# The down projection of a two-layer hybrid decoder with seven block products in place of eight for part of its blocks

### Which function is being tuned?

```python
def layer(x, pos, attn_fn, ctx_b, ctx_c, ctx_d, h0, p):
    ...
    x = x + rms_norm(mix, p['g_post_mix'])
    hf = rms_norm(x, p['g_pre_ffn'])
    f = (jax.nn.silu(hf @ p['ffn_gate']) * (hf @ p['ffn_up'])) @ p['ffn_down']
    x = x + rms_norm(f, p['g_post_ffn'])
    return x, (k, v, ki, new_b, new_c, new_d, h_new.astype(x.dtype))
```

### What does the change do?

The 11 pairs of hidden chunks are taken in three slabs of 4, 4 and 3 pairs, and the 8 output chunks in four rounds of two. A unit is one slab in one round, an item one block of weights of a unit. In round 0, and for the slab of 3 pairs in each round, a unit still takes eight block products (four items with two halves each). The other six units take seven products on summed weights and on differences of the hidden values (T2, T3, T4). GpSimd and VectorE build those differences in round 0; GpSimd subtracts the token halves of the even hidden chunks already in the gate/up stage. Weights are loaded by unit, in two parts of two transfers, into two sets of buffers. Outputs are put together by VectorE from kept products and banks (`out_piece`). x comes back in two transfers at the end of the projection instead of one at its start. At the end of gate/up, VectorE lowers W22 ahead of the last `out_sum`. The loops over output chunks are unrolled. Two small tiles move into a new tile for the sum of squares, and some semaphores are shared.

```diff
+        W21 = 8
+        SLABS = [(0, 4), (8, 4), (16, 3)]
+        DOWN_UNITS = [(0, 0), (0, 1), (0, 2)] + [(m, slab) for m in range(1, KC // 2) for slab in (2, 0, 1)]
+        SEVEN_UNITS = [d for d, (m, slab) in enumerate(DOWN_UNITS) if m and slab < 2]
+        DOWN_ITEMS = [(d, q) for d in range(len(DOWN_UNITS))
+                      for q in ((W11, S1, S2, W12, S4, S3, W22) if d in SEVEN_UNITS else (W11, W12, W21, W22))]
+        ITEM_AT = {item: i for i, item in enumerate(DOWN_ITEMS)}
+        UNIT_AT = [ITEM_AT[d, W11] for d in range(len(DOWN_UNITS))]
+        ITEM_BLOCK = [4, 0, 1, 3, 2]
+        M1, M2, M3, M4, M5, M6, M7, M8 = 6, 0, 7, 3, 4, 5, 1, 2
+        ROUND_OUT = [0, 4, 12, 20]
...
+        def outs_done(m, kind):
+
+            first = {M1: 2, M2: 2, M3: 2, M7: 4, M8: 4, M4: 4}
+            later = {M6: 1, M1: 2, M2: 2, M3: 4, M7: 5, M8: 7, M5: 7, M4: 8}
+            return ROUND_OUT[m] + (later if m else first)[kind]
...
-                    def down(q, col):
-                        k, n = DOWN_PARTS[q]
-                        src = row(d["ffn_down"], l).rearrange("o (k p) n -> p (o k) n", p=P)[:, k:k + n, bass.ds(col, P)]
-                        sp.dma_start(raw[q][:, 0:n, :], src).then_inc(raw_in[q], 16)
-
-                    for q, up, half in ((0, 0, 0), (2, 0, 1), (1, 1, 0), (3, 1, 1)):
-                        sp.wait_ge(*past(layer, *((weight_lo, 14 * SEVENS - 14 + 7 * up + W22 + 7) if half else
-                                     (products, 14 * SEVENS - 14 + 7 * up + W12 + 7))))
-                        down(q, 0)
-                    sp.wait_ge(*past(layer, products, 14 * SEVENS + W22 + 7))
-                    sp.dma_start(x_flat, x_store).then_inc(x_back, 16)
-                    with sp.Fori(1, KC) as m:
-                        for q in range(4):
-                            sp.wait_ge(*past(layer, part_lo, m * 4 + (DN0 + q - 3)))
-                            down(q, m * P)
...
+                    def down(unit, c):
+
+                        m, slab = DOWN_UNITS[unit]
+                        k, n = SLABS[slab]
+                        src = row(d["ffn_down"], l).rearrange("o (k two p) n -> p (o two) k n", p=P, two=2)
+                        for odd in range(2):
+                            sp.dma_start(raw[unit % 2 + 2 * c][:, 4 * odd:4 * odd + n, :],
+                                         src[:, odd, k // 2:k // 2 + n, (2 * m + c) * P:(2 * m + c + 1) * P])\
+                              .then_inc(raw_in[unit % 2 + 2 * c], 16)
+
+                    for unit, c in ((0, 0), (0, 1), (1, 0), (1, 1)):
+                        sp.wait_ge(*past(layer, *((weight_lo, 14 * SEVENS - 14 + 7 * unit + W22 + 7) if c else
+                                     (products, 14 * SEVENS - 14 + 7 * unit + W12 + 7))))
+                        if (unit, c) == (1, 1):
+                            sp.wait_ge(*past(layer, products, done(SEVENS - 1, 1, S3)))
+                        down(unit, c)
+                    for unit in range(2, len(DOWN_UNITS)):
+                        for c in range(2):
+                            sp.wait_ge(*past(layer, products, item_done(unit - 2, W22 if c else W12)))
+                            down(unit, c)
+                    for half in range(2):
+                        sp.wait_ge(*past(layer, products, item_done(len(DOWN_UNITS) - 2 + half, S2)))
+                        sp.dma_start(x_flat[:, 2 * QUAD * half:2 * QUAD * (half + 1)], x_store[:, 2 * QUAD * half:2 * QUAD * (half + 1)])\
+                          .then_inc(x_back, 16)
...
-                    def down_products(i, c, first=False):
-
-                        pe.wait_ge(*past(layer, down_ready, i * 4 + (2 * c + 2)))
-                        for q, (k, n) in enumerate(DOWN_PARTS):
-                            pe.wait_ge(*past(layer, part_lo, i * 8 + (DN0 + 4 * c + q + 1)))
-                            if first:
-                                pe.wait_ge(*past(layer, hidden_lo, k + n))
-                            split_product(pair(c), q, chunks(hid_hi, FFC), chunks(hid_lo, FFC), range(k, k + n), q == 0, q == 3, k,
-                                          *((d_hi, d_lo) if first and q < 2 else (w_hi, w_lo))).then_inc(down_part, 1)
-
-                    down_products(0, 0, True)
-                    down_products(0, 1)
-                    with pe.Fori(1, KC // 2) as i:
-                        for c in range(2):
-                            down_products(i, c)
-                    sum_added(pair(2), ffn_squares, 2 * (KC - 2), down_ready, 2 * KC + 3)
...
+                    for i, (unit, q) in enumerate(DOWN_ITEMS):
+                        m, slab = DOWN_UNITS[unit]
+                        pe.wait_ge(*past(layer, weight_lo, ITEM0 + i + 1))
+                        if unit not in SEVEN_UNITS:
+                            if q == W11 and m == 0:
+                                pe.wait_ge(*past(layer, hidden_lo, (8, 16, 22)[slab]))
+                            for h, to in enumerate({W11: (M1 if slab < 2 else M2, M3), W12: (M2, M3),
+                                                    W21: (M7 if slab < 2 else M4, M8), W22: (M4, M8)}[q]):
+                                start = q in (W11, W21) and (unit == 0 or m > 0) or unit == 0 and h == 0
+                                if start:
+                                    bank_free(m, to)
+                                last = block_products(i, q, to, hidden_block(slab, q in (W12, W22), h), start)
+                        else:
+                            to = {W11: M1, S1: M5, S2: M6, W12: M2, S4: M3, S3: M7, W22: M4}[q]
+                            if q in (S2, S3, W22):
+                                pe.wait_ge(*past(layer, operand_lo, 7 + 3 * slab + {S2: 1, S3: 2, W22: 3}[q]))
+                                t = {S2: 2, S3: 3, W22: 4}[q]
+                                operands = t_hi[t][slab], t_lo[t][slab]
+                            else:
+                                operands = hidden_block(slab, q in (W12, S4), q in (S1, S4))
+                            start = slab == 0 and to in (M1, M5, M6, M7)
+                            if start and (m > 1 or to in (M1, M7)):
+                                bank_free(m, to)
+                            last = block_products(i, q, to, operands, start)
+                        last.then_inc(products, 1)
...
+                    def item_upper(i):
+
+                        unit, q = DOWN_ITEMS[i]
+                        n = SLABS[DOWN_UNITS[unit][1]][1]
+                        if q in (S1, S2, S3, S4):
+                            act.wait_ge(*past(layer, weight_sums, SUM0 + 4 * SEVEN_UNITS.index(unit) + {S1: 1, S3: 2, S2: 3, S4: 4}[q]))
+                        else:
+                            act.wait_ge(*past(layer, raw_in[unit % 2 + (2 if q in (W21, W22) else 0)],
+                                              16 * (2 + SEVEN_FROM + SEVENS) + 32 * (unit // 2 + 1)))
+                        if i >= 5:
+                            act.wait_ge(*past(layer, products, PRODUCT0 + i - 4))
+                        else:
+                            act.wait_ge(*past(layer, products, 14 * SEVENS + (3, 4, 5, 7, 10)[i]))
+                        act.copy(a_hi[ITEM_BLOCK[i % 5]][:, 0:n, :], down_made_of(unit, q, n)).then_inc(weight_hi, 1)
...
+                    def out_squares(m, h=None):
+
+                        at = ROUND_OUT[m // 2]
+                        done = (2, 4) if m < 2 else (4, 8)
+                        act.wait_ge(*past(layer, outs_read, OUT0 + at + (7 if h == 1 else done[m % 2])))
+                        if m >= 3 and h != 0:
+                            act.wait_ge(*past(layer, added, KC - 2 + m - 2))
+                        to = down_squares[m % 2] if m else sq_sum[:, :]
+                        part = slice(0, T) if h is None else slice(h * HALF, (h + 1) * HALF)
+                        act.activation(to[:, part], u[:, m, part], ACT.Square).then_inc(out_ready, 1)
...
+                    def item_lower(i):
+
+                        unit, q = DOWN_ITEMS[i]
+                        n = SLABS[DOWN_UNITS[unit][1]][1]
+                        dve.wait_ge(*past(layer, weight_hi, ITEM0 + i + 1))
+                        dve.tensor_tensor(down_lo_of(unit, q, n), down_made_of(unit, q, n),
+                                          a_hi[ITEM_BLOCK[i % 5]][:, 0:n, :].bitcast(F32), ALU.subtract).then_inc(weight_lo, 1)
+
+                    def down_sums_123(unit):
+
+                        n, at = SEVEN_UNITS.index(unit), unit % 2
+                        f0, f1 = raw[at], raw[at + 2]
+                        for half in range(2):
+                            dve.wait_ge(*past(layer, raw_in[at + 2 * half], 16 * (2 + SEVEN_FROM + SEVENS) + 32 * (unit // 2 + 1)))
+                        if n:
+                            dve.wait_ge(*past(layer, products, item_done(SEVEN_UNITS[n - 1], S1)))
```

(206 more changed lines are left out.)

70 lines of the change are left out of this document (36 added, 34 removed).

### What did one profiled run look like?

How to read it: one execution, slowest core, us unless ns; L and a number is a source line. 1 busy time by engine, 2 the same in 40 slices (tenths; PEclk the granted TensorE clock), 3 DMA queues, 4 the chain that set the end, 5 groups by cost and what they waited for, 6 DMA issues and landing times.

```text
span 1449.4 us, 29315 instructions
## 1 busy us (share of the span) xinstructions
PE 1369.5 (94%) x11014; PEld 1263.5 (87%) x11014; DVE 1020.9 (70%) x2147; ACT 652.2 (45%) x1202; POOL 156.4 (11%) x126
## 2 busy tenths in 40 slices
PE   6999989998999999999889998899989999999997
PEld 5799874787999999999777997748979999999996
DVE  5699898735899999322377989977269999982223
ACT  4533245444556666322254423445355566662222
POOL 0034222021000000001000432211100000000000
PEclk9999999999999999999979999899989999999998
DMA  7443241221523333433344332322322333334321
GB/s 270 125 126 89 73 103 61 104 72 35 164 85 102 101 103 106 156 95 91 98 164 128 98 88 79 83 76 90 90 94 84 103 101 107 104 105 150 90 84 59
DMA packets 224036, 149.85 MB, mean 103 GB/s; under 512 B 13666, under 2 KB 218954, under 8 KB 222902
## 3 DMA queue, kind: packets, MB, share of 16 engines
q1 hardware_dynamic: 221318, 141.09, 32.6%
q0 software_dynamic: 2624, 7.48, 1.4%
HBM read 128.92 MB, written 16.03 MB: 100 GB/s over the span
## 4 chain that ended last, share of the span: by engine, by line
PE 77%; DVE 18%; issue 2%; ACT 2%; POOL 1%; DMA 1%; SPq 0%; DVEq 0%; ACTq 0%
PE PS L689 28%; PE PS L1157 24%; PE PS L786 8%; DVE arena L1867 2%; PE PS L913 2%; DVE chunk_best L1863 2%; PE PS L1122 1%; DVE side L2032 1%; PE PS L759 1%; PE PS L705 1%; PE PS L761 1%; PE PS L760 1%; PE PS L668 1%; PE PS L723 1%; PE PS L337 1%
## 5 line engine op out<-in xcount | busy, mean ns | idle before, releaser
L1157 PE MATMUL PS<-b_hi,a_hi 128*128 128x260 f32 x1008 | 285.8, 284 | 3.0 <-DVE last_lo L2380 2.2
L1157 PE MATMUL PS<-b_lo,a_hi 128*128 128x260 f32 x1008 | 283.9, 282 | 0.0
L2185 DVE TENSOR_TENSOR w_lo<-ring,w_hi 128x640 fp32r<-128x640 f32 (+2 forms) x88 | 87.5, 994 | 239.1 <-ACT w_hi L1412 239.1
L1157 PEld LDWEIGHTS PS<-b_hi,a_hi 128*128 128x128 f32 x1008 | 189.6, 188 | 4.6 <-DVE last_lo L2380 2.7
L1157 PEld LDWEIGHTS PS<-b_lo,a_hi 128*128 128x128 f32 x1008 | 190.1, 189 | 0.0
L1412 ACT CAST w_hi<-ring 128x1024 fp32r<-128x1024 f32 (+2 forms) x92 | 80.1, 871 | 229.5 <-PE PS L689 227.5
L689 PE MATMUL PS<-hid_hi,w_lo 128*128 128x260 f32 x656 | 132.1, 283 | 0.0
L689 PE MATMUL PS<-hid_hi,w_hi 128*128 128x260 f32 x656 | 132.0, 282 | 0.0
L689 PE MATMUL PS<-hid_lo,w_hi 128*128 128x260 f32 x656 | 131.8, 282 | 0.0
L2540 POOL TENSOR_TENSOR w_lo<-ring,w_hi 128x1024 fp32r<-128x1024 f32 x36 | 86.3, 2400 | 362.6 <-ACT w_hi L1301 362.6
L786 PE MATMUL PS<-u_hi,w_hi 128*128 128x260 f32 x576 | 123.3, 296 | 0.8 <-POOL w_lo L2540 0.4
(11 more groups left out here) (406 smaller groups left out, 3285.8 us busy)
## 6 DMA issues: line engine op xcount, KB each, us to landing
ring<-in_ffn_gate SPq DMA_DIRECT2D x44, 512.0 KB, 3.7
ring<-in_ffn_up SPq DMA_DIRECT2D x44, 512.0 KB, 3.7
ring<-in_w_in SPq DMA_DIRECT2D x36, 512.0 KB, 3.6
ring<-in_ffn_down SPq DMA_DIRECT2D x32, 384.0 KB, 3.4
ring<-in_ffn_down SPq DMA_DIRECT2D x32, 320.0 KB, 3.1
x_store<-x SPq DMA_DIRECT2D x4, 2080.0 KB
x<-x_store SPq DMA_DIRECT2D x4, 2080.0 KB, 8.3
ring<-in_w_out SPq DMA_DIRECT2D x16, 512.0 KB, 4.3
```

The costliest lines, as they stand in the source:

```text
L1157: ins = pe.matmul(bank(ACC[up][to])[:, 0:HALF], w[:, k, :], b[:, k, :], start=(start and k == 0 and w is whi and b is bhi), stop=(k == KC ...
L2185: dve.tensor_tensor(w_lo[part % 2][:, 0:n, :], raw[part % 4][:, 0:n, :], w_hi[part % 2][:, 0:n, :].bitcast(F32), ALU.subtract).then_inc(pa ...
```

### How fast was the old version?

| quantity | value |
|---|---|
| median of three runs | 1450.87 us (1449.97 to 1451.52) |
| the profiled execution, its span | 1449.4 us |
| PE busy | 1369.5 us (94%) |
| PE weight load busy | 1263.5 us (87%) |
| DVE (VectorE) busy | 1020.9 us (70%) |
| ACT (ScalarE) busy | 652.2 us (45%) |
| POOL (GpSimd) busy | 156.4 us (11%) |
| last down projection, 1300 to 1428 us: PE, DVE, ACT, POOL busy | 128.00, 30.18, 32.96, 7.86 us |

### Did it help?

Change in run time: +1.6%.

| | before | after |
|---|---|---|
| median | 1451.19 us (1449.97 to 1452.22, 4 runs) | 1474.24 us (1471.60 to 1481.67, 4 runs) |
| profiled execution, span | 1449.4 us | 1479.9 us |
| PE busy | 1369.5 us (94%) | 1371.2 us (93%) |
| DVE busy | 1020.9 us (70%) | 1167.9 us (79%) |
| ACT busy | 652.2 us (45%) | 682.7 us (46%) |

The ratio after to before is 1.0163 (95% interval 1.0141 to 1.0184): slower by about 23 us. The profiled execution is the longest of the four (1481.67 us), so its own length isn't the median's; where the time goes is read from its stages.

What follows compares the result with a forecast made beforehand. TensorE was taken to bound the down projection. Gains of 17.3 us (removed matmuls) and 1 (entry), less 13.4 (round boundaries) and 0.6 (tail), made 4.3 us gained: 1446.5 us, range 1438 to 1453.

Steps and rivals of the forecast that it cites:

- Removed matmuls: Down projection, rounds 1 to 3: 21 matmuls in place of 24 per seven-product chunk pair, 72 fewer per layer, 17.3 us gained.
- Round boundaries: Down projection: TensorE stands about 2.2 us at each of three per layer while VectorE awaits a load; 13.4 us lost.
- Most hide behind TensorE: Added weight sums, differences and output pieces mostly cost nothing: a seven-product unit lasts 10.1 us, its 11 VectorE passes 7.6.
- The strongest rival that the prediction named: Round 0: VectorE's differences and lowerings wait on GpSimd, 2 us late twice per layer; 8 us, 1454.5 us; slower overall 0.13.
- Small terms: Entry: W22 lowered earlier gains about 0.5 us per layer, 1 in all; tail: output piece before its square loses 0.6.

### Why was the prediction wrong?

The prediction said 1446.5 us, a gain of 4.3 us; the changed kernel took 1474.24 us against 1451.19. The main cause of the difference: while one of GpSimd's eight difference passes per layer runs, at the start of the down projection, VectorE's passes with both inputs in SBUF wait for its end. They take 2.6 to 2.9 us in place of 0.69, TensorE starves for 6.5 us per layer, and its clock falls behind that wait. With only those passes left out, and with them the low parts of the hidden values in the differences, the kernel took 1452.57 us, 21.7 us less; with the passes kept but moved to VectorE and the output pieces moved ahead of the weight sums it took 1436.87 us, 14.1 us under the kernel before (1450.94 us beside those runs).

The profiled executions show the same in the stage alone, from the last product of gate and up to the last matmul (first layer, second layer):

| kernel | down projection |
|---|---|
| before | 126.6, 126.6 us |
| changed | 135.1, 138.4 us |
| changed, output pieces ahead of the weight sums | 128.1, 128.1 us |
| changed, GpSimd's eight passes left out | 124.9, 124.9 us |
| changed, both of these | 117.9, 117.9 us |
| changed, eight passes on VectorE, pieces ahead | 117.9, 117.9 us |

Point by point:

- **Removed matmuls, 17.3 us: right.** With both waits away the down projection's 984 matmuls took 117.9 us in place of 126.6 for 1,056, 8.7 us per layer.
- **Round boundaries, 13.4 us: right.** At each of three boundaries per layer VectorE was to wait for a load and make three sums before it frees TensorE's banks, and TensorE to stand 2.2 us. The trace shows 6.6 and 6.3 us for three boundaries in each layer, 12.9 us together. Moving the pieces ahead of the sums took the kernel from 1474.24 to 1458.06 us, 16.2 us; what of the 3.3 us beyond the waits is the clock and what differs between executions anyway isn't settled.
- **"Most hide behind TensorE": this step failed.** It was argued from VectorE's passes at their usual length in a unit of seven products, and GpSimd's difference passes in round 0 had no term in the sum at all. They cost 21.7 us. Every GpSimd pass with such work waiting on VectorE held up one VectorE pass: at the entry of the second layer three of them (two lowerings and a product of gate and up) took 8.3 us in place of 2.1, and the third item's lowering came 4.9 us after TensorE needed it. In the changed kernel TensorE waits in four places in round 0, 6.6 and 6.5 us in the two layers. The Trainium skill, page "SBUF — State Buffer", section "Who interferes with whom", says that a VectorE instruction with two SBUF inputs contends with a GpSimd instruction that reads SBUF. The same page of the Trainium skill, section "SBUF: two separate sides", says that whichever of the two starts first holds the shared ports for the whole instruction while the other is blocked. The trace agrees: a VectorE pass of 0.69 us took 2.92 beside a GpSimd pass of 2.87 us and ended 0.56 us behind it.
- **The strongest rival that the prediction named had the place but not the mechanism.** It let VectorE's own twelve difference passes and lowerings wait for GpSimd's data, at 8 us in all and 1454.5 us. But VectorE waits for GpSimd nowhere in the changed kernel's down projection, so it wasn't the data. With GpSimd's passes left out and VectorE's number of passes kept, TensorE doesn't wait in round 0, and with eight passes more on VectorE it still doesn't, so it wasn't the amount of work.
- **The clock wasn't in the sum.** The waits were priced at their own length. In the profiled execution the granted clock was 0.80 in the ten microseconds that hold the 4.9 us wait, and 0.86 in the next ten with TensorE busy throughout; in the 4 us that hold the first round boundary it was 0.82. The last down projection took 138.4 us from the end of gate/up: 117.9 us are what the matmuls take at full clock and 13.1 us are waits (6.6 and 6.5), which leaves about 7.4 us. An estimate of 5.6 us of that is the clock: 58 of the 984 matmuls follow one another 0.22 us apart in place of 0.12. In the first layer 28 do, all behind the waits of round 0. In the same execution's first layer, and with GpSimd's passes left out, the clock was 1.00 at boundaries with the same 2.2 us waits, so that this part differs from place to place and execution to execution; when it falls there isn't settled.
- **Small terms.** At the entry VectorE's new order took the gap before the last gate/up product from 1.1 to 0.7 us, 0.4 us per layer where 0.5 was forecast. The tail from the last product to the sum of squares grew from 0.77 to about 1.05 us, the 0.3 us that was forecast. Not foreseen: at the start of the seven-product stage of gate/up TensorE waits 1.3 us for a lowering in place of 0.2, since ScalarE's cast of the even hidden chunk now waits for GpSimd's subtraction of the token halves, and VectorE's queue stands behind it. By the chain of waits that is the cause; no run took it away alone. It stands in all the changed kernels; 1.1 us in each layer is most of what the gain of 14.1 us, with the passes on VectorE and the pieces moved, lacks to the 17.3 of the removed matmuls.

The sign could have been read before. In the trace of the kernel before, far from the change, a GpSimd pass (first row) overlaps three VectorE passes (third row), with both tensors in SBUF, that take 4.31 us; the same three take 2.32 us when GpSimd is idle (second row):

```profile
215.67 2.41 POOL L2540 TENSOR_TENSOR w_lo<-ring,w_hi 128x1024 fp32r<-128x1024 f32 x1 [7.47 <-ACT w_hi L1301]
```

```profile
213.07 2.32 DVE L2032 SCALAR_TENSOR_TENSOR side<-hid,par,side 128x511 f32<-128x511 f32 x3
...
215.89 4.31 DVE L2032 SCALAR_TENSOR_TENSOR side<-hid,par,side 128x511 f32<-128x511 f32 x3
```

### What carries over to other kernels?

Before work is given to an idle GpSimd, look in the trace for a VectorE pass that overlaps a GpSimd pass and compare its length with the same pass alone: here eight passes per layer that were free by the sum of busy times cost 21.7 us, and the same eight on the busier VectorE, spread out, cost nothing that shows. VectorE's busy time doesn't tell, since it holds the waiting. In an in-order queue, place what frees another engine's buffers ahead of what waits for a load; moving the output pieces ahead of three sums gave 16.2 us. A wait of TensorE can cost more than its length: in the ten microseconds behind those that held one of 4.9 us the granted clock was 0.86.

### What did the runs show of the hardware?

- VectorE and GpSimd took turns pass by pass when both had work queued and VectorE's passes had both inputs in SBUF: GpSimd's passes of 1,040 elements took 2.44 us beside VectorE passes that read PSUM and 2.87 to 2.89 us in the row that followed, and one VectorE pass of 0.69 us ended about 0.55 us behind each of those.
- A VectorE pass with one input in PSUM and one in SBUF wasn't held up: the output sum of 260 columns took 0.41 us in the middle of a GpSimd pass of 2.87 us, against 0.43 with GpSimd idle. The Trainium skill, page "SBUF — State Buffer", section "Who interferes with whom", says that a VectorE instruction with at most one SBUF input, outside the two-port modes, doesn't contend with GpSimd; this row agrees.
